# Projecting V last in each head pair of a mixed attention layer

### What does this kernel compute?

```python
h = rmsnorm(x, g_norm) * (1.0 + scale) + shift            # scale, shift, gate from c @ w_ada
q_sb, k_sb, v_sb, q_fx, k_fx, v_fx, g_path, f_logit = split(h @ w_in)
# stick-breaking: strictly causal
log_rem = where(causal, log_sigmoid(-z), 0.0)              # z = q.k / 8
after = cumsum(log_rem, reverse=True) - log_rem
a = where(causal, exp(log_sigmoid(z) + after), 0.0);  o_sb = a @ v_sb
# forgetting attention
logits = q.k / 8 + cum_q - cum_k                           # cum = cumsum(log_sigmoid(f_logit + b_f))
o_fx = softmax(where(causal, logits, -inf)) @ v_fx
y = concat([rmsnorm(o_sb, g_grp), rmsnorm(o_fx, g_grp)]) * silu(g_path)
out = rmsnorm(x + (1.0 + gate) * (y @ w_out), g_final)
```

### Which lines change?

The blocks of the next pair are projected in the order q, k, g, v in place of q, v, k, g. V is now projected in steps 12 to 15, its first half is transposed in step 14 and its second in step 2 of the pair that uses it, in place of steps 9 and 10 of the pair before. K's two halves, projected in steps 4 to 7, are copied out in steps 5 to 8, in place of 9 to 12; g's in 9 to 12, in place of 13 to 16. In a stick-breaking pair ScalarE copies V's first half out in step 13 ahead of the scores.

```diff
--- before.py
+++ after.py
@@ -72,7 +72,7 @@
     blocks = [(0, "q"), (0, "k"), (0, "v"), (-1, "f")]
     for p in range(PAIRS):
         if p + 1 < PAIRS:
-            blocks += [(p + 1, "q"), (p + 1, "v"), (p + 1, "k"), (p, "g")]
+            blocks += [(p + 1, "q"), (p + 1, "k"), (p, "g"), (p + 1, "v")]
         else:
             blocks += [(p, "g")]
     N_FIRST = 4
@@ -113,16 +113,15 @@
 
     LO_BEHIND = (0, 5, 8, 13)
 
-    K_SECOND, K_WHOLE = 10, 11
-
-    V_NEXT, V_FIRST = (9, 10), 2
+    K_SECOND, K_WHOLE = 6, 7
+    V_STEPS = [STEPS - 2, 2]
     t_items = []
     for g in all_units + [UNITS]:
         p, i = g // STEPS, g % STEPS
-        if i in V_NEXT and p + 1 < PAIRS:
-            t_items.append(("V", p + 1, V_NEXT.index(i)))
-        if g == V_FIRST:
-            t_items.append(("V", 0, 1))
+        if g < UNITS and i == V_STEPS[0] and p + 1 < PAIRS:
+            t_items.append(("V", p + 1, 0))
+        if g < UNITS and i == V_STEPS[1]:
+            t_items.append(("V", p, 1))
         if g < UNITS and (p, i) == (PAIRS - 1, SUMS_AT):
             t_items += [("SS", p - 2, 0), ("SS", p - 1, 0)]
         if g == UNITS:
@@ -1042,18 +1041,21 @@
                 if p == LAST and i == SUMS_AT + 1:
                     act.wait_ge(s_rv, 3)
                     nc.scalar.activation(rms_s[:, 0:TB], rms_v[:, 0:TB], ACT.Sqrt).then_inc(s_rs, 1)
-                if i in V_NEXT and p + 1 < PAIRS:
-                    vt_out(p + 1, V_NEXT.index(i))
-                if g == V_FIRST:
-                    vt_out(0, 1)
-                if i == 2 and p >= 1:
-                    square_pair(p - 1)
+                if i == V_STEPS[0] and p + 1 < PAIRS:
+                    vt_out(p + 1, 0)
+                if i == V_STEPS[1]:
+                    vt_out(p, 1)
+                    if p >= 1:
+                        square_pair(p - 1)
                 if g % 2 == 0 and g >= 2:
                     values_out(g // 2 - 1)
                 pt_out(g)
                 scores_first = g + 2 < UNITS and is_sb(g + 2)
                 if i == K_SECOND and is_sb(g):
                     proj_out(u - 1, first=False)
+                v_first = is_sb(g) and i == V_STEPS[0] - 1
+                if v_first:
+                    proj_out(u)
                 if scores_first:
                     scores_out(g + 2)
                 if g == 0:
@@ -1065,7 +1067,7 @@
                     if i == 3:
                         proj_out(u - 1)
                         proj_out(u)
-                elif i % 2 == 1 and u < len(units):
+                elif i % 2 == 1 and u < len(units) and not v_first:
                     proj_out(u, second=is_sb(g) and i == K_WHOLE)
                 if i % 2 == 0 and 2 * N_FIRST < u < len(units) + 1 and not (is_sb(g) and i in (K_SECOND, K_WHOLE + 1)):
                     proj_out(u - 1, first=False)
@@ -1750,10 +1752,10 @@
                         sb_part(n)
                 if (p, i) == (LAST, SUMS_AT):
                     sum_squares(p - 2)
-                if i in V_NEXT and p + 1 < PAIRS:
-                    transpose_v(p + 1, V_NEXT.index(i))
-                if g == V_FIRST:
-                    transpose_v(0, 1)
+                if i == V_STEPS[0] and p + 1 < PAIRS:
+                    transpose_v(p + 1, 0)
+                if i == V_STEPS[1]:
+                    transpose_v(p, 1)
                 if g + 2 < UNITS:
                     scores(g + 2)
                 if g % 2 == 0 and g >= 2:
```

### What did one profiled run look like?

One profiled execution on the slowest core, in us unless ns is written; L12 is line 12 of the kernel. 1 busy time (PEld: TensorE's weight loads), 2 busy tenths in 40 slices (PEclk: granted clock), 3 DMA queues, 4 the chain that ended last, 5 costly groups with the idle time before them and its releaser, 6 DMA issues.

```text
span 730.7 us, 10802 instructions
## 1 busy us (share of the span) xinstructions
PE 696.0 (95%) x3830; PEld 583.4 (80%) x3830; DVE 481.2 (66%) x992; ACT 425.8 (58%) x885; POOL 368.2 (50%) x329
## 2 busy tenths in 40 slices
PE   2889999999999999999999999999999999999995
PEld 0667887888888888888888888888888888888884
DVE  4977997855565658555657585556575855555566
ACT  5875768765574657655756576557565756233222
POOL 1020466477875454788755546867566563321100
PEclk9999999999999999999999999999999999999998
DMA  9942141233443010234430102454213078882222
GB/s 353 409 166 87 57 144 33 87 102 116 158 156 100 20 59 1 102 115 160 156 97 22 58 1 90 157 178 169 74 65 102 22 264 275 275 271 82 86 116 115
DMA packets 35463, 93.14 MB, mean 127 GB/s; under 512 B 4297, under 2 KB 5961, under 8 KB 34898
## 3 DMA queue, kind: packets, MB, share of 16 engines
q1 hardware_dynamic: 28450, 73.71, 29.0%
q0 software_dynamic: 5376, 14.68, 6.4%
q10 hardware_dynamic: 1584, 4.05, 1.4%
HBM read 68.81 MB, written 23.63 MB: 127 GB/s over the span
## 4 chain that ended last, share of the span: by engine, by line
PE 68%; POOL 12%; DVE 8%; issue 7%; ACT 4%; DMA 0%; DVEq 0%; ACTq 0%; POOLq 0%
PE psum L1690 12%; PE psum L1591 10%; PE psum L1592 10%; PE psum L1599 10%; PE psum L1654 7%; PE psum L1678 7%; PE psum L1623 4%; PE psum L1622 3%; POOL work L700 3%; DVE work L1243 2%; POOL work L713 2%; POOL w_lo L646 2%; POOL w_lo L648 2%; POOL w_hi L640 2%; DVE work L1151 1%
## 5 line engine op out<-in xcount | busy, mean ns | idle before, releaser
L1591 PE MATMUL psum<-h_hi,w_hi 128*128 128x512 f32 x448 | 185.4, 414 | 0.0
L1592 PE MATMUL psum<-h_lo,w_hi 128*128 128x512 f32 x448 | 175.7, 392 | 0.0
L700 POOL TENSOR_TENSOR work<-work 128x127 f32<-128x127 f32 (+3 forms) x64 | 85.1, 1332 | 159.2 <-DVE work L1243 159.2
L950 ACT ACTIVATE pt_hi<-psum 128x512 fp32r<-128x512 f32 (+1 forms) x192 | 87.4, 490 | 91.2 <-PE psum L1654 87.2
L1304 DVE TENSOR_TENSOR pt_lo<-psum,pt_hi 128x512 fp32r<-128x512 f32 (+1 forms) x192 | 100.7, 552 | 53.5 <-ACT pt_hi L950 51.7
L1599 PE MATMUL psum<-h_hi,w_lo 128*128 128x512 f32 x448 | 120.1, 390 | 0.0
L1243 DVE TENSOR_TENSOR_SCAN work<-work 128x128 f32<-128x128 f32 (+3 forms) x64 | 97.2, 1519 | 30.5 <-ACT work L911 30.1
L1599 PEld LDWEIGHTS psum<-h_hi,w_lo 128*128 128x128 f32 x448 | 84.1, 188 | 18.3
L1591 PEld LDWEIGHTS psum<-h_hi,w_hi 128*128 128x128 f32 x448 | 84.7, 189 | 14.9
L1592 PEld LDWEIGHTS psum<-h_lo,w_hi 128*128 128x128 f32 x448 | 84.5, 189 | 14.6
L706 POOL TENSOR_SCALAR work<-work,small 128x128 f32<-128x128 f32 (+3 forms) x64 | 47.7, 747 | 90.8 <-DVE small L1266 90.7
(11 more groups left out here) (186 smaller groups left out, 1337.6 us busy)
## 6 DMA issues: line engine op xcount, KB each, us to landing
w_raw<-in_w_blocks SPq DMA_DIRECT2D x30, 512.0 KB, 4.2
w_split_scratch<-work SPq DMA_DIRECT2D x16, 512.0 KB, 3.0
work<-in_x SPq DMA_DIRECT2D x12, 512.0 KB, 7.8
work<-in_w_ada_t SPq DMA_DIRECT2D x10, 512.0 KB, 6.5
y_split_scratch<-work SPq DMA_DIRECT2D x10, 512.0 KB, 3.3
v_stack_early<-in_w_ada_t SPq DMA_DIRECT2D x8, 512.0 KB, 3.3
work<-forget_scratch SPq DMA_DIRECT2D x8, 512.0 KB, 5.1
work<-in_w_out SPq DMA_DIRECT2D x16, 256.0 KB, 3.1
```

The costliest lines, as they stand in the source:

```text
L700: nc.gpsimd.tensor_tensor(U[g % 2][:, 0:n - 1], U[g % 2][:, 0:n - 1], R[g % 2][:, 1:n], ALU.mult).then_inc(s_prob, 1)
L950: nc.scalar.activation(pt_hi[:, a:e, (g % 2) * P:(g % 2 + 1) * P], bank, ACT.Copy).then_inc(s_thi, 1)
L1591: nc.tensor.matmul(bank, hi, h_hi[:, c_, cols], start=(c_ == 0), stop=False)
L1592: nc.tensor.matmul(bank, hi, h_lo[:, c_, cols], start=False, stop=False)
```

### What were the times without the change?

| what | value |
|---|---|
| time, median of 3 runs | 732.46 us (732.04 to 734.68) |
| the profiled execution's own time | 732.46 us, span 730.7 us |
| TensorE matmul busy | 696.0 us (95%) |
| VectorE busy | 481.2 us (66%) |
| ScalarE busy | 425.8 us (58%) |
| GpSimd busy | 368.2 us (50%) |
| granted TensorE clock, mean | 0.995 of full |
| share of the chain that ended last | PE 68%, POOL 12%, DVE 8%, issue 7%, ACT 4% |

### What was expected?

TensorE sets the time over most of the kernel, so at most some 7 us of waits could be won; 3.3 + 1.5 + 1.0 - 1.4 - 0.5 = 3.9 us of loss gave 736.4 us, range 730 to 742.

### Did it help?

Run time went up by 0.9%.

The changed kernel took 739.77 us (median, 738.69 to 739.99) against 732.56 us for the kernel before beside it: 7.2 us more, a ratio of 1.009 with an interval of 1.0067 to 1.0112. The profiled execution took 738.17 us, with a span of 736.4 us against 730.7 us, so the two traces show 5.7 us of it.

The account below looks back on a forecast made before the run.

Parts of the forecast that it names:

- slower by over 0.5%: Whole kernel: the changed kernel takes over 0.5% longer than the kernel before, chance 0.45.
- VectorE's term: Pair 0: of K's 5.5 us of subtractions, some 2.2 us fit in VectorE's idle time, 3.3 us push TensorE back.
- ScalarE's logarithms, delayed by K's copies, would cost 1 us: Pair 0, step 7: K's copies meet the forget gate's logarithms on an already busy ScalarE, 1 us more.
- The 1.1 us of idle TensorE: Pair 0, step 7: TensorE idle for 1.1 us where ScalarE was already busy 7.04 of 8 us.
- The wait of 1.4 us before V would come back: TensorE's one wait before a transpose of V goes away, a gain of 1.4 us.
- At the pair borders 0.5 us would come back: Pair borders: V leaves VectorE free where the gate's eviction was, a gain of about 0.5 us.
- A loss of 1.5 us in the three later stick-breaking pairs: Later stick-breaking pairs: K's 5.5 us more nearly fills VectorE, at most about 0.5 us lost in each of three.

### Why was the prediction right about the direction and too small?

Predicted were 736.4 us, 730 to 742, with slower by over 0.5% the likeliest; measured were 739.8 us, so 7.2 us of loss where 3.9 were summed. The main mechanism was the right one, K's evictions moved into the part of pair 0 where VectorE and ScalarE have no room. The sizes of most terms were off, and one had the wrong sign. That the sum came as near as it did is partly luck: VectorE's term was 2.5 us too large, and without that error the same sum would have given 1.4 us of loss, 733.9 us.

**The main cause is pair 0.** With the new order in pair 0 alone the kernel took 738.26 us, 5.6 us above the 732.65 us of the kernel before; with the new order in every pair but 0 it took 733.83 us, 1.2 us above. K's eight subtractions and eight copies in pair 0 meet VectorE's sums of the gate columns and ScalarE's logarithms of the forget gate. Both delays lie one behind the other ahead of GpSimd's products, and TensorE's transposes of step 11 came 3.04 us later, counted from step 6. With VectorE's subtractions for K in pair 0 cut to 16 of 512 columns 0.80 us of that came back, with ScalarE's copies cut in the same way 1.64, with both 2.45, and with both the kernel took 735.93 us against 732.82 us for the kernel before beside it. Read from the traces the loss is 0.80 + 1.64 + 0.59 + 1.5 us in pair 0, as told below, and 1.0 us in pairs 1 to 6, together 5.5 of the 5.7 us by which the traces differ.

**Of K's 5.5 us on VectorE, 3.3 would push TensorE back:** too much for VectorE. It did make the waits foreseen, 1.46 us for the low probabilities and 0.83 us for K's bank at 108 to 111 us, where the kernel before waited 0.63. But only 0.80 us of them reached step 11. Without K's subtractions TensorE merely reached the next wait sooner, and that one grew from 2.0 to 3.1 us.

**ScalarE's logarithms, delayed by K's copies, would cost 1 us:** too little, 1.64 us. The 1.1 us of idle TensorE from 114 to 122 us that was named beside this term was another wait, the one before V that ended at 122.24 us. At step 7 four copies of K (2.45 us) replaced one of V (0.63 us) ahead of the logarithms, which with three table loads end in front of the sigmoids of step 10. VectorE's scan, GpSimd's product for step 10, GpSimd's split of the next weights into high and low parts and its product for step 11 hang on them in series.

**A term that the prediction did not have, GpSimd's:** the remaining 0.59 us, which neither cut removed. From the start of GpSimd's product for step 10 to the transposes of step 11 there were 8.86 us before (119.36 to 128.22), 9.44 us in the changed kernel (121.65 to 131.09) and 9.45 us with both cuts. The splits in between took 0.6 us less in the changed kernel, but the product for step 11 and what follows it took 2.33 us instead of 1.16. In the kernel before two subtractions of K stood on VectorE at that place (126.75 to 128.15 us), and the next scan began only at 128.18 us, behind the product (127.06 us); with K gone from there the scan began at 128.08 us, ahead of the product (128.76 us). That the order of the two decides it is read from the traces; no run isolated it.

**The wait of 1.4 us before V would come back:** no. That wait vanished, but TensorE stood 2.0 us at the same step for low probabilities. Both waits stood behind the same operation, VectorE's scan of the forget gate: in the kernel before it ended at 121.44 us, V's subtractions at 122.10 and the wait at 122.24; in the changed kernel it ended at 123.74 us, the subtraction for the low probabilities at 124.76 and the wait at 124.81. A wait that goes is only worth something if nothing behind it ends later.

**At the pair borders 0.5 us would come back:** the wrong sign in pair 0. In step 14 of a stick-breaking pair V's subtractions stand on VectorE behind a scan of 1024 columns, and TensorE waits 0.83 us for the bank of transposes they hold. The rows of the changed kernel in pair 0, VectorE's and TensorE's:

```profile
144.43 2.29 DVE L1245 TENSOR_TENSOR_SCAN work<-work 128x1024 f32<-128x1024 f32 x1 [1.70 <-ACT work L910]
146.64 0.73 DVE L1285 TENSOR_TENSOR v_stack<-psum,v_stack 128x256 fp32r<-128x256 f32 x2
```

```profile
147.42 0.55 PE L1656 MATMUL psum<-ident,work 128*128 128x128 f32 x3 [0.83 <-DVE v_stack L1285]
```

With the 0.44 us of the four transposes that moved there, steps 11 to 15 of pair 0 cost 1.5 us more: their transposes were 2.87 us late at step 11 and 4.35 us at step 15. This is read from the trace; no run took V's transposes out of step 14 alone. The transposes that left steps 9 and 10 gave nothing in return, as step 11 was held by GpSimd.

**A loss of 1.5 us in the three later stick-breaking pairs:** the size is about right, the reason only in part: with the old order kept in pair 0 alone all later pairs together cost 1.2 us. This is a balance: the same 0.83 us in each and up to 0.5 us for K's bank, against waits of 1.2 us for GpSimd at step 3 that vanished. They vanished because GpSimd's product for step 3 became 1.2 us faster. GpSimd and VectorE there in pair 2, first in the kernel before, then in the changed one:

```profile
235.52 2.27 POOL L700 TENSOR_TENSOR work<-work 128x511 f32<-128x511 f32 x1
235.09 1.81 DVE L1243 TENSOR_TENSOR_SCAN work<-work 128x640 f32<-128x640 f32 x1 [0.67 <-ACT work L911]
```

```profile
240.02 1.09 POOL L699 TENSOR_TENSOR work<-work 128x511 f32<-128x511 f32 x1
240.51 1.96 DVE L1245 TENSOR_TENSOR_SCAN work<-work 128x640 f32<-128x640 f32 x1 [0.76 <-ACT work L910]
```

Before, the scan began first and the product took 2.27 us; in the changed kernel, with V's transposes and evictions now in step 2, the scan began after the product, which took 1.09 us. This is the opposite of what happened at step 11 of pair 0.

**What is left open:** the traces differ by 5.7 us, the medians by 7.2. TensorE's stretch at about 610 to 622 us runs at the lower clock for a length that differs from one execution to the next (0.57 from 610 to 614 us in the profile before, 1.00 from 606 to 630 us in that of the changed kernel, 0.50 from 618 to 622 us with the new order in pair 0 alone). From step 0 to step 15 of pair 7 it took 82.65 us in the changed kernel's trace and 83.88 us in that of the kernel with both cuts, where the clock was 0.50 from 614 to 618 us. This may be most of the other 1.5 us; no run isolated it.

### What carries over to other kernels?

Before moving work between steps, list for each engine what else stands in the target steps in the one iteration that is unlike the others, since an average over all iterations hides it: here 66% of VectorE over the span and 94% at the place. When one engine's load is found to bind, follow the chain on through the other engines to the next step; two delays in series add up, and removing one may only lengthen the next wait. Where two engines slow each other, look at which of the two operations begins first. Price a drop of the clock by whether the instruction behind it was held by another engine anyway.

### What did the runs show of the hardware?

**The lower clock in step 10 of pair 0 cost nothing.** After its idle of 2.0 us in pair 0 the changed kernel's TensorE was granted 0.50 (1.2 GHz) from 126 to 128 us, and its 128x512 matmuls came 0.43 us apart, against 0.23 at 1.00. The twelve matmuls of that step's projection took 4.40 us (125.60 to 130.00), those of the next step 2.83. Still step 11 wasn't later for it: its transposes start 2.32 to 2.34 us after GpSimd's product for that step begins, in the changed kernel at the lower clock (128.76 and 131.09 us, no wait) as with ScalarE's copies cut at the full clock (127.38 and 129.72 us, a wait of 1.76 us). The slower matmuls filled a wait. In the run with the logarithms one step earlier the clock fell at step 7 instead, after waits of 1.46 and 0.83 us: the twelve matmuls there took 4.22 us (110.70 to 114.92) against 2.84 (110.38 to 113.22), and the transposes of step 8 came 1.4 us later, but those of step 11 again stood 1.82 us for GpSimd. At about 614 us, in pair 7, a drop seems to cost up to 1.2 us (83.88 against 82.65 us for that pair).

**VectorE and GpSimd slow each other.** In the kernel before, one gate column took 1.21 us with GpSimd idle and 2.23 beside GpSimd's splits, and a scan of 128 columns took 1.14 us at the end of a product, against 0.42 us at its shortest (at 219.23 us). VectorE's timeline of the kernel before, and GpSimd's:

```profile
106.92 1.14 DVE L1243 TENSOR_TENSOR_SCAN work<-work 128x128 f32<-128x128 f32 x1
107.98 2.23 DVE L1151 CUSTOM_DVE_ANT_0 v_stack_early<-v_stack_early,work 128x1024 f32<-128x1024 f32 x1
...
116.18 1.21 DVE L1151 CUSTOM_DVE_ANT_0 v_stack_early<-v_stack_early,work 128x1024 f32<-128x1024 f32 x1
```

```profile
104.82 2.96 POOL L700 TENSOR_TENSOR work<-work 128x1023 f32<-128x1023 f32 x1
107.74 1.39 POOL L646 TENSOR_TENSOR w_lo<-w_raw,w_hi 128x512 fp32r<-128x512 f32 x1
109.10 2.27 POOL L648 TENSOR_TENSOR w_lo<-w_raw,w_hi 128x512 fp32r<-128x512 f32 x1
```

The scan that began at 106.92 us ended at 108.06, just after the product at 107.78, and the column begun at 107.98 ended at 110.21, 1.1 us after the split begun at 107.74; the next split, begun at 109.10, took 2.27 us, and ended 1.2 us after the column: each seems to wait for the other's operation in turn. The Trainium skill, "SBUF — State Buffer", "Who interferes with whom", says that a VectorE operation with two inputs in SBUF contends with a GpSimd operation that reads SBUF, and that this contention is an exclusive lock; these durations fit it, and the subtractions of K, which read one input from PSUM, kept to 684 ns on average in pair 0 before and after. This is why taking work off one of the two engines here also moved the durations of the other.
